# Key normalisation as the exponential's scale, in a hybrid decoder layer on eight cores

## The diff under test

The inputs are no longer normed. GpSimd casts XT to bf16 (HT), eight casts a block, and writes the squares in eight instructions; it starts on the next block after the fills of the current one. One item GS replaces St and G: 8 gate matmuls and 8 sums of squares, each with 32 output columns, written to four strips of 32 partitions of one bank (k-chunks 0 and 4 to strip 0, and so on). VectorE copies the bank to GSB; item T, four fp32 matmuls with GSB as the stationary matrix and a 0/1 matrix SELG as moving one, adds the strips and turns them: tokens on partitions, 9 columns a tile (8 gates and the sum of squares). ScalarE makes RC = rsqrt(mean) from 128x4 elements. Gates, softplus and decay are then computed on 128x32 elements; the cumulative sum over tokens is item C, three fp32 matmuls with a triangular matrix and a matrix of ones. The keys are stored unnormed, and RC is the per-partition scale of the exponential; the values get WR = WCOL x RC. The dilated part's final division has 3 ScalarE steps instead of 4, and its units stand at slightly other cycles.

```diff
-            seq += [("G", b, 0)] + [("K", b, i) for i in range(3)]
-            seq += [("St", b + 1, 0)] if b + 1 < NB else []
-            seq += [("K", b, 3), ("W", b, 0)] + [("V", b, i) for i in range(4)]
+            return ([("GS", b, 0, ONE), ("K", b, 0, ALL), ("K", b, 1, HEAD), ("T", b, 0, ONE), ("K", b, 1, REST),
+                     ("K", b, 2, ALL), ("K", b, 3, HEAD), ("C", b, 0, ONE), ("K", b, 3, REST)]
+                    + [("V", b, i, ALL) for i in range(4)])
...
-        DS_AT = (0, 2, 5, 7, 10, 12, 15, 17, 20, 22, 25, 27)
+        DS_AT = (1, 3, 5, 7, 10, 13, 15, 17, 19, 22, 25, 27)
...
TensorE
-                    mm = e.matmul(bank, ONESB, XSQ[:, kc, :], start=first, stop=last)
...
-                    mm = e.matmul(bank[0:8, :], WKV[:, kc, 1024:1032], HT[b % 2][:, kc, :], start=first, stop=last)
...
-                        mm = e.transpose(bank[:, 8 * j:8 * j + 8], WROW[:, 128 * j:128 * (j + 1)], IDF[64:72, 64:72])
...
+                if k == "GS":
+                    e.wait_ge(p_h, b + 1)
+                    e.wait_ge(p_xsq, b + 1)
+                    for kc in range(8):
+                        r = kc % 4
+                        e.matmul(bank[32 * r:32 * r + 32, :], WG[:, kc, :], HT[b % 2][:, kc, :], start=(kc < 4), stop=False)
+                    for kc in range(8):
+                        r = kc % 4
+                        mm = e.matmul(bank[32 * r:32 * r + 32, :], ONE8, XSQ[:, kc, :], start=False, stop=(kc >= 4))
+                    mm.then_inc(t_gs, 1)
+                elif k == "T":
...
+                    e.wait_ge(v_gs, b + 1)
+                    for j in range(4):
+                        mm = e.matmul(bank[:, 16 * j:16 * j + 9], GSB[:, 128 * j:128 * (j + 1)], SELG, start=True, stop=True)
+                    mm.then_inc(t_t, 1)
+                elif k == "C":
+                    e.wait_ge(v_ip, b + 1)
+                    e.matmul(bank[:, 32:40], ONESF, IP.rearrange("p (h t) -> p h t", t=4)[:, :, 3], start=True, stop=True)
+                    e.matmul(bank[:, 0:32], ONESF, IP, start=True, stop=False)
+                    e.matmul(bank[:, 0:32], TRIM, GSP, start=False, stop=True).then_inc(t_c, 1)
...
ScalarE
-                    e.activation(out=PT[u % 4], in_=S_ps[u % 2], func=AF.Exp).then_inc(a_exp, 1)
+                    if u == slot_start[s]:
+                        e.wait_ge(a_rc, 2 * (s - 1))
+                    e.activation(out=PT[u % 4], in_=S_ps[u % 2], func=AF.Exp, scale=RC[s % 2][:, kt:kt + 1]).then_inc(a_exp, 1)
...
VectorE
-                for kc in kcs:
-                    ins = e.tensor_tensor(out=HT[b % 2][:, kc, :], in0=XT[:, kc, :], in1=RSTD, op=ALU.mult)
...
GpSimd
-                e.tensor_tensor(out=XSQ, in0=XT, in1=XT, op=ALU.mult).then_inc(p_xsq, 1)
...
+                for k0 in range(0, 8, 1):
+                    ins = e.tensor_tensor(out=XSQ[:, k0:k0 + 1, :], in0=XT[:, k0:k0 + 1, :], in1=XT[:, k0:k0 + 1, :], op=ALU.mult)
+                ins.then_inc(p_xsq, 1)
+
+            def rounded(b):
...
+                for k0 in range(8):
+                    ins = e.tensor_copy(out=HT[b % 2][:, k0, :], in_=XT[:, k0, :])
+                ins.then_inc(p_h, 1)
...
             squares(0)
+            rounded(0)
             for c in range(NCYC):
                 for k, b, i in items_at.get(c - 2, ()):
-                    if k == "St":
-                        normed(b)
-                for k, b, i in items_at.get(c - 6, ()):
-                    if k == "St" and b + 1 < NB:
-                        squares(b + 1)
-                for k, b, i in items_at.get(c, ()):
-                    if k == "W":
+                    if k == "C":
                         filled(b)
+                        if b + 1 < NB:
+                            squares(b + 1)
+                            rounded(b + 1)
```

More of the change, by code:

```diff
@@ L391, in group_items @@
-        def group_items(s):
-            seq = []
-            for b in (2 * (s - 1), 2 * (s - 1) + 1):
-                seq += [("G", b, 0)] + [("K", b, i) for i in range(3)]
-                seq += [("St", b + 1, 0)] if b + 1 < NB else []
-                seq += [("K", b, 3), ("W", b, 0)] + [("V", b, i) for i in range(4)]
[L397 to L405, removed]
+        WEIGHT = {"GS": 4, "T": 2, "C": 1, "K": 1, "V": 1}
@@ new lines, in build_program, with block_items, numbered @@
+        ALL, HEAD, REST, ONE = tuple(range(8)), (0, 1, 2, 3), (4, 5, 6, 7), (0,)
+        def block_items(b):
+            return ([("GS", b, 0, ONE), ("K", b, 0, ALL), ("K", b, 1, HEAD), ("T", b, 0, ONE), ("K", b, 1, REST),
+                     ("K", b, 2, ALL), ("K", b, 3, HEAD), ("C", b, 0, ONE), ("K", b, 3, REST)]
+                    + [("V", b, i, ALL) for i in range(4)])
+        pr_bank, pr_before, last_in = {}, {}, [None, None]
+        def numbered(k, b, i, bank):
+            pr_bank[k, b, i] = bank
+            for n in (0, 1) if k == "DS" else (bank,):
+                pr_before[(k, b, i), n] = last_in[n]
+                last_in[n] = (k, b, i)
@@ new lines, in build_program @@
+        for s in range(1, DIL_SLOT):
+            seq = block_items(2 * s - 2) + block_items(2 * s - 1)
+            total, n, bank = sum(WEIGHT[k] * len(kcs) for k, _, _, kcs in seq), 0, 0
+            for k, b, i, kcs in seq:
+                if kcs[0] == 0:
+                    bank = 1 - bank
+                    numbered(k, b, i, bank)
+                if k in ("T", "C"):
+                    bank = 1 - bank
+                for kc in kcs:
+                    c = slot_first[s] + n * slot_cycles[s] // total
+                    mm_at.setdefault(c, []).append((k, b, i, kc))
+                    n += WEIGHT[k]
+                    if k not in ("K", "V") or kc == 7:
+                        done_at[k, b, i] = c
@@ L406, in build_program @@
+        free_cycles = [o for o in range(32) if o not in DS_AT]
+        per_free = [("GS",), (("K", 0),), ("T", ("K", 1)), (("K", 2),), ("C", ("K", 3)), (),
+                    (("V", 0),), (("V", 1),), (("V", 2),), (("V", 3),)]
+        do_at = {}
+        for j, o in enumerate(DS_AT):
+            o += 2
+            while o in DS_AT or o in do_at:
+                o += 1
+            do_at[o] = j
         ds_at = {}
@@ L420, in build_program @@
                     ds_at[c] = key
-                    numbered(*key)
+                    numbered(*key, 0)
                     done_at[key] = c
                     continue
[L424 to L428, removed]
+                todo = []
+                if s < 1 + NSLOT:
+                    n = free_cycles.index(o)
+                    b = 2 * (s - 1) + n // 10
+                    todo += [(it, b, 0) if it in ("GS", "T", "C") else (it[0], b, it[1]) for it in per_free[n % 10]]
+                if o in do_at:
+                    todo.append(("DO", m, do_at[o]))
                 for k, b, i in todo:
-                    numbered(k, b, i)
-                    mm_at.setdefault(c, []).extend((k, b, i, kc) for kc in range(1 if k in ("W", "DO") else 8))
+                    bank = 1 - bank
+                    numbered(k, b, i, bank)
+                    mm_at.setdefault(c, []).extend((k, b, i, kc) for kc in range(8 if k in ("K", "V") else 1))
                     done_at[k, b, i] = c
-            assert not seq
         items_at = {}
@@ L616, in dil_store @@
                 e.dma_start(out=OT_s[m], in_=OTD).then_inc(d_otd, 16)
-            inputs(0)
+            e.dma_start(out=FC[:, 0:288], in_=cst_d).then_inc(d_cst, 16)
+            e.dma_start(out=XT, in_=xT_v[:, :, 512 * NOWN:512 * (NOWN + 1)]).then_inc(d_x, 16)
             for c in range(NCYC + 6):
-                for k, b, i in items_at.get(c - 5, ()):
-                    if k == "St" and b + 1 < NB:
+                for k, b, i in items_at.get(c, ()):
+                    if k == "GS" and b + 1 < NB:
                         inputs(b + 1)
@@ L977, in act_forgetting @@
                 for k, b, i in items_at.get(c, ()):
-                    bank = PR_ps[pr_item[k, b, i] % 2]
-                    if k == "St":
-                        e.wait_ge(t_st, b + 1)
-                        if b >= 1:
[L982 to L989, removed]
+                    if k == "T":
+                        e.wait_ge(v_ts, b + 1)
+                        e.activation(out=LNC, in_=TSB[:, :, 8], func=AF.Ln, bias=EPS, scale=1.0 / 1024).then_inc(a_ln, 1)
+                        e.wait_ge(a_ln, b + 1)
+                        e.activation(out=RC[b // 2 % 2][:, 4 * (b % 2):4 * (b % 2) + 4], in_=LNC, func=AF.Exp,
+                                     scale=-0.5).then_inc(a_rc, 1)
+                for k, b, i in items_at.get(c - 1, ()):
+                    if k == "T":
+                        e.wait_ge(v_gz, 2 * b + 2)
+                        e.activation(out=GZ, in_=GZ, func=AF.Exp, scale=-1.0).then_inc(a_ge, 1)
+                        e.wait_ge(a_ge, b + 1)
+                        if b >= 1:
+                            e.wait_ge(t_c, b)
```

(56 more changed lines are left out.)

243 lines of the change are left out of this document (107 added, 136 removed).

## What the kernel has to compute

```python
h = rmsnorm(x, g_mix_pre[layer])            # x * rsqrt(mean(x*x) + 1e-6) * g
proj = h @ w_in[layer]
fq, fk, fv, fgate, dq, dk, dv = jnp.split(proj, split_points, axis=-1)
log_f = jax.nn.log_sigmoid((fgate + b_f[layer]).astype(jnp.float32))
...
# forgetting_attention: c = cumsum(log_f)
s = einsum('bhqd,bhkd->bhqk', qi, k) * scale
s = s + ci[..., :, None] - c[..., None, :]
s = where(key_pos <= q_pos, s, -inf)
o = einsum('bhqk,bhkd->bhqd', softmax(s), v)
```

## Baseline

| | before |
|---|---|
| time, median of 3 runs | 2988.7 us (2986.61 to 3001.45) |
| profiled execution, its own time | 2991.92 us |
| span of its slowest core | 2990.4 us |
| PE busy | 2497.4 us (84%) |
| ACT busy | 1738.6 us (58%) |
| DVE busy | 1382.2 us (46%) |
| POOL busy | 584.3 us (20%) |
| chain that ended last: PE, DVE, ACT, POOL | 65%, 12%, 8%, 3% |

### Profiler output for the unedited kernel

How to read it: one execution, slowest core, us unless ns; L and a number is a source line. 1 busy time by engine, 2 the same in 40 slices (tenths; PEclk the granted TensorE clock), 3 DMA queues, 4 the chain that set the end, 5 groups by cost and what they waited for, 6 DMA issues and landing times.

```text
span 2990.4 us, 42453 instructions; the slowest of 8 cores (2959.6 to 2990.4 us)
## 1 busy us (share of the span) xinstructions
PE 2497.4 (84%) x13176; PEld 1015.2 (34%) x13176; DVE 1382.2 (46%) x1447; ACT 1738.6 (58%) x2283; POOL 584.3 (20%) x310
## 2 busy tenths in 40 slices
PE   3899989999999999889789798898204797988996
PEld 1344434333333333333333333343001343433443
DVE  4553213444545444555555555554644444353532
ACT  2423265677677767777667667679533644645421
POOL 3561012233222233122221122110420000000000
PEclk9999999999999999999999999999657898999998
DMA  8741122323234343542431231211451234334353
GB/s 238 253 166 50 36 92 99 113 92 113 86 124 120 112 141 121 115 111 69 97 107 43 80 101 51 85 38 47 137 186 68 67 105 153 104 122 130 107 175 116
DMA packets 205716, 326.84 MB, mean 109 GB/s; under 512 B 68912, under 2 KB 109104, under 8 KB 204592
## 3 DMA queue, kind: packets, MB, share of 16 engines
q1 hardware_dynamic: 182432, 263.82, 28.4%
q0 software_dynamic: 4640, 34.08, 5.0%
q10 hardware_dynamic: 18432, 26.22, 2.4%
HBM read 279.50 MB, written 88.08 MB: 123 GB/s over the span
## 4 chain that ended last, share of the span: by engine, by line
PE 65%; DVE 12%; issue 8%; ACT 8%; DMA 3%; POOL 3%; SPq 1%; ACTq 0%; DVEq 0%; POOLq 0%
PE psall L763 12%; PE psall L817 8%; PE psall L742 7%; PE psall L808 7%; PE psall L1552 4%; PE psall L1527 4%; PE psall L674 4%; PE psall L1538 4%; PE psall L804 2%; ACT arena L969 2%; DVE arena L1172 2%; PE psall L797 2%; PE psall L681 2%; DMA arena<-xT 2%; PE psall L841 2%
## 5 line engine op out<-in xcount | busy, mean ns | idle before, releaser
L969 ACT ACTIVATE arena<-psall 128x1024 bf16<-128x1024 f32 x960 | 928.1, 1021 | 372.0 <-PE psall L742 369.4
L763 PE MATMUL psall<-arena 128*128 128x512 bf16 (+3 forms) x2112 | 547.2, 382 | 18.5 <-ACT arena L969 9.3
L742 PE MATMUL psall<-arena 64*128 64x512 bf16 (+3 forms) x2112 | 342.3, 385 | 41.3 <-ACT arena L969 30.3
L1355 POOL TENSOR_TENSOR arena<-arena 128x4096 bf16<-128x4096 f32 x30 | 210.6, 7020 | 497.6 <-DMA arena<-xT 497.6
L817 PE MATMUL psall<-arena 128*128 128x512 bf16 x960 | 247.6, 395 | 58.4 <-DVE arena L1287 45.5
L763 PEld LDWEIGHTS psall<-arena 128*128 128x128 bf16 x2112 | 194.8, 99 | 287.5 <-issue 97.0
L808 PE MATMUL psall<-arena 128*128 128x512 bf16 x960 | 243.9, 388 | 0.8 <-DVE arena L1232 0.6
L1362 POOL TENSOR_TENSOR arena<-arena 128x512 bf16<-128x512 f32 x60 | 88.1, 1491 | 678.1 <-ACT arena L1017 678.1
L1172 DVE TENSOR_TENSOR arena<-arena 128x512 bf16<-128x512 f32 x180 | 191.5, 1109 | 30.5 <-ACT arena L1017 30.5
L1527 PE MATMUL psall<-arena 128*128 128x512 bf16 x704 | 177.9, 398 | 29.4 <-DMA arena<-Wg_b 17.0
L1299 DVE TENSOR_TENSOR arena<-psall,arena 128x512 bf16<-128x512 f32 x120 | 83.0, 692 | 215.0 <-PE psall L817 215.0
(11 more groups left out here) (152 smaller groups left out, 3171.9 us busy)
## 6 DMA issues: line engine op xcount, KB each, us to landing
arena<-xT SPq DMA_DIRECT2D x42, 2048.0 KB, 12.3
R_s<-arena SPq DMA_DIRECT2D x56, 512.0 KB, 2.8
arena<-Wg_b SPq DMA_DIRECT2D x88, 256.0 KB, 2.8
arena<-Wu_b SPq DMA_DIRECT2D x88, 256.0 KB, 2.8
arena<-Wd_b SPq DMA_DIRECT2D x176, 128.0 KB, 2.2
arena<-DV_s SPq DMA_DIRECT2D x88, 192.0 KB, 3.0
DV_s<-arena ACTq DMA_DIRECT2D x48, 192.0 KB, 4.0
arena<-w SPq DMA_DIRECT2D x4, 2048.0 KB, 19.6
```

Source lines behind the costliest of these rows:

```text
L742: mm = e.matmul(S_ps[u % 2][:, 512 * hh + c0:512 * (hh + 1)], KX[s % 2][rows, hp, 128 * kt:128 * (kt + 1)], q, start=True, stop=(s >= 2))
L763: mm = e.matmul(O_ps[:, 512 * hh + c0:512 * (hh + 1)], VX[s % 2][:, kt, 2 * hp + hh, :], PT[u % 4][:, 512 * hh + c0:512 * (hh + 1)], start ...
L969: e.activation(out=PT[u % 4], in_=S_ps[u % 2], func=AF.Exp).then_inc(a_exp, 1)
L1355: e.tensor_tensor(out=XSQ, in0=XT, in1=XT, op=ALU.mult).then_inc(p_xsq, 1)
```

## Expected

The prediction took TensorE to set the time in the slots; from 2989 us, less 48 us for its saved work and 32 us for waits behind VectorE, plus 10 us for GpSimd stops: 2919 us, 8 in 10 between 2865 and 2970 us.

## Measured

New time over old: 0.9427, so faster.

Four executions of the kernel after gave a median of 2823.2 us (2822.55 to 2828.4), against 2995.07 us (2986.61 to 3007.29) for the kernel before: a ratio of 0.9427, 95% interval 0.9387 to 0.9467.

The account below looks back on a forecast made before the run.

Parts of the forecast that it names:

- The direction: Whole kernel: faster at 0.87, within 0.5% at 0.07, slower at 0.06.
- TensorE's bound: In the slots TensorE sets the time, busy 280.92 of 300 us; work leaving its stream is worth nearly its own length.
- TensorE's saved work: GS for St and G saves 2.1 us, T and C cost 0.5 us; net 1.6 us a block, about 48 us.
- the sum's second term: VectorE loses norming products, some 5 us a block; a third of TensorE's 98 us of waits returns, about 32 us.
- The risk that did not come: GpSimd's added work between C and the next GS causes short TensorE stops, some 10 us in all.
- the strongest way to a slower kernel: Multi-pass fp32 matmuls (7 x 0.5 us a block) and slow GpSimd casts stopping TensorE 3 us each GS; about 3030 us.

## Review

### Why the prediction was wrong

The forecast was 2919 us; the kernel took 2823.2 us.

**The direction and TensorE's bound were right.** The prediction said that TensorE sets the time, since it was busy 281 of 300 us. That held for time added to it: with the 16 narrow matmuls of a block put on one strip of the array, 2.6 us a block longer, the kernel took 2904.24 us instead of 2823.2 us, the full 30 x 2.6 us.

**TensorE's saved work came out near the forecast by luck, and did not all arrive.** The prediction took 1.6 us a block from replacing the sum of squares, the gates and the small transposes. Measured between starts of matmuls, the sums and gates took 3.8 us a block before (3.5 us in the prediction), and the same on four strips 0.98 us (1.4 us in the prediction). The seven small fp32 matmuls take 0.81 and 0.59 us, against 0.41 us for the four transposes: 1.0 us more, not 0.5 us. These are two misses, 0.7 us of saving and 0.5 us of cost, which nearly cancel; net 1.8 us. The small matmuls of the kernel after, core 4:

```profile
856.70 0.28 PE L826 MATMUL psall<-arena 128*128 128x8 f32 x2
...
857.29 0.38 PE L830 MATMUL psall<-arena 128*128 128x512 bf16 x1
...
889.59 0.96 PE L822 MATMUL psall<-arena 128*128 128x9 f32 x8
890.40 1.02 PE L777 MATMUL psall<-arena 128*128 128x512 bf16 x4
```

The first seven slots with foreign keys, those without the dilated part, hold 14 blocks, which makes 25 us. But they only went from 599 us, in a variant of the old kernel with its stops removed, to 596 us. The prediction left out that an exponential whose scale is read from a tile takes 1.11 us and not 1.02 us, 960 times. With the scale replaced by a constant the kernel took 2799.58 us, 24 us less, and these slots 585 us. So of the 48 us forecast about half was given back. Even with the constant only 13 of the 25 us arrived in these slots: TensorE then stood still for 10 us there, against 3 us in the variant.

**The step that failed is the sum's second term: "about 98 us of TensorE's waits ended with VectorE; I expect a third back, about 32 us".** It was mis-sized in two ways. First, nearly all those waits went, not a third: in the slots with foreign keys of core 0 about 106 us before, about 4 us after. I read them as one queue that is too full, when they had distinct causes. Second, the half clock that follows a long stop was not in the sum at all. On core 0, 11 of the 14 stops of 2.9 us in the slots without the dilated part were followed by 3.4 us at half the clock, 1.7 us lost each. In all, the lower clock cost core 0 about 19 us in these slots and 31 us in the next seven (21 and 19 us in the medians over the cores), and in the kernel after nothing on core 0 and at most 1.7 us on any core. The table of clocks was in front of me; I wrote "at 0.97 of the clock" as a fact of the chip and not as a cost of the stops.

**The main cause of the outcome** is the removal of TensorE's stops, nearly all of them behind VectorE, with the half clock that followed them, and not less arithmetic. In the 14 slots with foreign keys and projections the time fell from 1459 to 1314 us (medians over the cores of the whole stretch). TensorE's idle time fell from about 143 to 54 us, of it behind VectorE from 95 to 6 us, and what the lower clock cost from 41 us to nothing. That is about 130 of the 145 us; some 15 us are left for TensorE's shorter work less the longer exponentials. Four parts were tested:

- The turn of the two PSUM banks. Before, the first value matmul needed the bank that the last key projection had just filled, and two norming products stood in front of its evacuation: 2.95 us in each block, and in most blocks then the half clock. Moving only the four small transposes, so that the turn changes, took the old kernel from 2988.15 to 2940.55 us. The slots without the dilated part gained 60 us by it, of the 63 us that the whole change gave them; those with it took 10 us more. With only the bank's turn undone in the new kernel, the stop came back at 1.0 us a block and the kernel took 2845.7 us.
- GpSimd's squares as one instruction of 7.0 us. A VectorE product from two SBUF tiles beside it ended only after it. In eight instructions, in the old kernel with the transposes moved: 2908.97 and 2913.53 us, some 29 us less, of which 17 us lie in the slots with the dilated part.
- The positions of the dilated units within a slot: on top of that, about 2878 us, 33 us less. Here waits behind VectorE and behind ScalarE both became shorter, by 20 and 13 us.
- The norming products on VectorE. Ten products with nearly their load (6.1 us a block instead of 7.2 us) put back into the new kernel made it 2852.92 us, 30 us more, nearly all of it in the slots with the dilated part (743 instead of 717 us).

From about 2878 us to 2823.2 us are 55 us, and these 30 us are part of them. The other 25 us are the net of TensorE's shorter work, the longer exponentials, some 10 us gained before the first slot with foreign keys, and two differences that were not tested by themselves: the new pattern in which the projection items follow the dilated units, and the dilated part's division with one ScalarE step less. How these 25 us divide is open.

**The risk that did not come.** I feared stops at the narrow matmuls because GpSimd has more to do between two blocks, 10 us. The trace after shows no wait of theirs. GpSimd was ready in time, with casts of 0.68 us (I had taken at least 0.8 us from its fills) and squares of 8.0 us a block. Nor did the seven small fp32 matmuls take half a microsecond each, as the strongest way to a slower kernel had it; they take 0.2 us each. The 3030 us named for that way were also added up wrongly: they hold the matmuls (105 us less the 63 us saved) but not the 3 us of waiting at each of 30 blocks that it spoke of, another 90 us.

### What to carry to other kernels

When one pool of banks is shared in turn, an item that needs a bank but hardly any time on TensorE hands the next long item a bank that is still being read; put such an item into the middle of another one and give its turn back. Price a stop of TensorE with the granted clock of the microseconds after it, and when the clock over a busy stretch is a few per cent under 1.00, look for a repeated stop. Cut GpSimd's long instructions where VectorE reads two SBUF tiles beside them, take busy times from cores whose records are complete, and check what moving a factor into an activation's scale does to its length.

### What the hardware showed beyond that

- With the bank's turn undone in the new kernel, 14 stops of about 1.0 us (the longest 1.35 us) in the slots without the dilated part were followed by no fall of the granted clock, on any core. Of the 14 stops of 2.9 to 3.1 us of the old kernel's core 0, 11 were followed by 3.4 us at the lower level, beginning within 1.4 us of the restart, and three were not. With VectorE's load put back, the one stop of 2.1 us was followed by such a fall on all eight cores. So a stop well under 2.9 us can cost the clock, and one of 2.9 us does not always.
- An exponential of 128x1024 took 1021 ns with constants and 1113 ns with the scale read from a tile, 92 ns more at the same shape.
- A norming product of 128x512 had a mean of 1.1 us in the kernel before; in the variant with the transposes moved, four in a row took 2.48 us, 0.62 us each:

```profile
880.41 2.48 DVE L1182 TENSOR_TENSOR arena<-arena 128x512 bf16<-128x512 f32 x4
```

The mean of such a group hides what it waits for while it runs.
